# Scores and a filter layer as pairs of 64-row products on the two halves of the array

## What was changed

The keys lose their zero padding: one copy of the 64 channels of a key head lies on the lower 64 partitions and one on the upper. Each product of 128 rows becomes two of 64 rows, one on each half of the array's rows, with half the columns each and each into a bank of its own. The indexer's eight score products become three groups (four tiles of the first queries, then twice two tiles of the second), with both banks of a group rectified after it. The attention of block 1 does the same for its two tiles of a group, with one increment of the semaphore in place of two. The differential attention uses banks 4 and 5 for its two maps; the turned probabilities go to bank 3, so from there on the dense halves rotate over three banks in place of four. The last hidden layer of the filter is computed on both halves of the partitions (its weights are loaded twice, side by side), and the output layer takes one half of the filters' weights from each half of the array. The memsets of the padding go.

```diff
-        hid3 = sb("hid3", [64, T])
+        hid3 = sb("hid3", [P, T])
...
-        bank = [ctx.enter_context(nc.psum_tensor(f"bank{b}", [P, 512], F32)) for b in range(8)]
+        banks = ctx.enter_context(nc.psum_tensor("banks", [P, 8, 512], F32))
+        bank = [banks[:, b, :] for b in range(8)]
...
-        kpad = area(12320, KV_HEADS, 2, T)
+        kboth = area(12320, KV_HEADS, T)
...
-        ikpad = area(15904, 2, T)
+        ikboth = area(15904, T)
...
-        fwo = area(21600, 2048)
+        fwo = area(21600, 2, 512)
...
-        kpad2 = area(7192, 4, 2, T)
+        k2 = area(7192, 4, T)
...
+        def index_tiles(a):
+
+            return ((0, (0, 1, 2, 3), P), (1, (0, 1), T), (1, (2, 3), T))[a]
...
+        def filter_rows(l):
+
+            return P if l == 2 else 64
...
             def dense_bank(job):
-                b = seq["bank"] % 4
+                b = seq["bank"] % seq["banks"]
...
-                    pe.wait_ge(S("filter loaded"), 48)
+                    pe.wait_ge(S("filter loaded"), 64)
...
-                    w, src = fw[0:64, l, :], hidbuf(l - 1)
+                    w, src = flat(fw[0:64, l:4, :]) if l == 2 else fw[0:64, l, :], hidbuf(l - 1)
                 ps = take(6, ("filter", l))
-                mm(ps[0:64, 0:T], w, src).then_inc(S("filter layer"), 1)
+                mm(ps[0:filter_rows(l), 0:T], w, src).then_inc(S("filter layer"), 1)
...
             def index_scores(a):
-                q, t = a // 4, a % 4
-                keys = P * (q + 1)
+
+                q, tiles, keys = index_tiles(a)
                 if a == 0:
                     wait_taken("ik")
-                wait_taken((1, t // 2))
-                ps = take(4 + a if a < 4 else 4 + a % 3, ("index", a))
-                mm(ps[:, 0:2 * keys], iqT[:, t, q * P:q * P + P], ikpad[:, :, 0:keys]).then_inc(S("index scores"), 1)
+                wait_taken((1, 0))
+                wait_taken((1, 1))
+                pss = [take((6 if a == 1 else 4) + side, ("index", a, side)) for side in range(2)]
+                for i, t in enumerate(tiles):
+                    for side in range(2):
+                        rows_of = slice(64 * side, 64 * side + 64)
+                        last = mm(pss[side][:, i * keys:i * keys + keys], iqT[rows_of, t, q * P:q * P + P],
+                                  ikboth[rows_of, 0:keys])
+                last.then_inc(S("index scores"), 1)
 
             dense_split(2, 0, 0)
-            for a in range(4):
-                index_scores(a)
+            index_scores(0)
             dense_split(2, 1, 0)
-            for a in range(4, 7):
-                index_scores(a)
+            index_scores(1)
             q1_stats(0)
             dense_split(3, 0, 0)
-            index_scores(7)
+            index_scores(2)
...
+                pss = [take(4 + side, ("att", a, side)) for side in range(2)]
                 for i in range(2):
-                    ps = take(4 + i, ("att", a, i))
-                    mm(ps[:, 0:2 * keys], qT[:, 2 * g + i, q * P:q * P + P], kpad[:, g, :, 0:keys])\
-                        .then_inc(S("att scores"), 1)
+                    for side in range(2):
+                        rows_of = slice(64 * side, 64 * side + 64)
+                        last = mm(pss[side][:, i * keys:i * keys + keys], qT[rows_of, 2 * g + i, q * P:q * P + P],
+                                  kboth[rows_of, g, 0:keys])
+                last.then_inc(S("att scores"), 1)
...
             def filters(o):
                 for jt in range(2):
+                    pss = [take(4 + 2 * jt + d, ("filter out", o, jt, d)) for d in range(2)]
                     for d in range(2):
-                        ps = take(4 + 2 * jt + d, ("filter out", o, jt, d))
-                        c = o * 1024 + d * 512
-                        mm(ps[:, :], hid3[0:64, jt * P:jt * P + P], fwo[0:64, c:c + 512]).then_inc(S("filter out"), 1)
+                        rows_of = slice(64 * d, 64 * d + 64)
+                        mm(pss[d][:, :], hid3[rows_of, jt * P:jt * P + P], fwo[rows_of, o, :]).then_inc(S("filter out"), 1)
...
             def att2_scores(a):
                 h, q = a // 2, a % 2
                 pe.wait_ge(S("heads roped"), 3 + h // 2)
-                ps = take(4, ("att2", a))
-                mm(ps[:, :], q2[:, h, q * P:q * P + P], kpad2[:, h, :, :]).then_inc(S("att2 scores"), 1)
+                pss = [take(4 + m, ("att2", a, m)) for m in range(2)]
+                for m in range(2):
+                    rows_of = slice(64 * m, 64 * m + 64)
+                    last = mm(pss[m][:, 0:T], q2[rows_of, h, q * P:q * P + P], k2[rows_of, h, :])
+                last.then_inc(S("att2 scores"), 1)
 
             def att2_turn(a):
                 pe.wait_ge(S("probs2"), a + 1)
-                ps = take(5, ("turn2", a))
+                ps = take(3, ("turn2", a))
...
             halves = [(n, h) for n in range(L2 + 6, L2 + 10) for h in range(2)]
+            seq["banks"] = 3
             att2_scores(0)
...
-            turn = seq["bank"] % 4
+            turn = seq["bank"] % 3
...
-                    sp.dma_start(fw[0:64, 2, :], I["filt_w3_2"][0]).then_inc(S("filter loaded"), 16)
+                    for side in range(2):
+                        sp.dma_start(fw[0:64, 2 + side, :], I["filt_w3_2"][0]).then_inc(S("filter loaded"), 16)
...
             def index_relu(a):
                 act.wait_ge(S("index scores"), a + 1)
-                if a >= 2:
-                    act.wait_ge(S("index sums"), a - 1)
-                n = 2 * P * (a // 4 + 1)
-                empty(A(relu[:, a % 2, 0:n], ps(("index", a))[:, 0:n], ACT.Relu), ("index", a))
+                if a:
+                    act.wait_ge(S("index sums"), a)
+                for side in range(2):
+                    empty(A(relu[:, side, :], ps(("index", a, side))[:, :], ACT.Relu), ("index", a, side))
...
-                for i in range(2):
-                    dve.wait_ge(S("att scores"), 2 * a + i + 1)
-                    for half_ in range(2):
-                        j = 2 * half_ + i
-                        ins = X.tensor_tensor_reduce(prob[:, j, 0:keys], ps(("att", a, i))[:, half_ * keys:(half_ + 1) * keys],
+                dve.wait_ge(S("att scores"), a + 1)
+                for side in range(2):
+                    for i in range(2):
+                        j = 2 * side + i
+                        ins = X.tensor_tensor_reduce(prob[:, j, 0:keys], ps(("att", a, side))[:, i * keys:(i + 1) * keys],
                                                      work[:, q, 0:keys], 1.0, FAR, ALU.add, ALU.max, mx[:, j:j + 1])
...
-                    for side in range(2):
-                        sl = slice(64 * side, 64 * side + 64)
-                        ins = X.tensor_tensor(kpad2[sl, 2 * (i - 2):2 * (i - 2) + 2, side, :], pair(rot[sl]), pair(rot2[sl]),
-                                              ALU.add)
-                    ins.then_inc(S("heads roped"), 1)
+                    X.tensor_tensor(k2[:, 2 * (i - 2):2 * (i - 2) + 2, :], pair(rot), pair(rot2), ALU.add)\
+                        .then_inc(S("heads roped"), 1)
...
-                link(X.tensor_reduce(mx[:, 0:2], pair(ps(("att2", a))[:, :]), AX.X, ALU.max))
+                link(X.tensor_reduce(mx[:, 0:2], banks[:, 4:6, 0:T], AX.X, ALU.max))
...
-            G.memset(ikpad, 0.0)
-            G.memset(kpad, 0.0)
...
-            pool.dma_start(fwo[0:64, :], I["filt_w_out_2"][0]).then_inc(S("filter out loaded"), 16)
+            fwo_cols = I["filt_w_out_2"][0].rearrange("h (o d c) -> d h o c", o=2, d=2)
+            for d in range(2):
+                pool.dma_start(fwo[64 * d:64 * d + 64, :, :], fwo_cols[d]).then_inc(S("filter out loaded"), 16)
```

More of the change, by code:

```diff
@@ L249, in two_layers @@
         probT = area(22624, 2, 512)
-        fw = area(23648, 3, 64)
+        fw = area(23648, 4, 64)
         farg = area(21600, 4, T)
@@ L405, in two_layers @@
         bank_of, dense_at, used_at = {}, {}, {}
-        seq = {"bank": 0, "dense": 0}
+        seq = {"bank": 0, "dense": 0, "banks": 4}
         def done(job):
@@ L747, in _ @@
             pe.wait_ge(S("filter hidden"), 3)
-            pe.wait_ge(S("filter out loaded"), 32)
+            pe.wait_ge(S("filter out loaded"), 48)
             filters(0)
@@ L1317, in hidden_sine @@
                 act.wait_ge(S("filter argument"), l + 1)
-                A(hidbuf(l), farg[0:64, 0, :], ACT.Sin).then_inc(S("filter hidden"), 1)
+                A(hidbuf(l), farg[0:filter_rows(l), 0, :], ACT.Sin).then_inc(S("filter hidden"), 1)
             def head_square(i, src, n=512):
@@ L1401, in pad_keys @@
                 for side in range(2):
-                    A(kpad[64 * side:64 * side + 64, g, side, :],
+                    A(kboth[64 * side:64 * side + 64, g, :],
                       knorm[64 * (g % 2):64 * (g % 2) + 64, (g // 2) * T:(g // 2) * T + T], ACT.Copy)\
@@ L1407, in index_relu @@
                 act.wait_ge(S("index scores"), a + 1)
-                if a >= 2:
```

(79 more changed lines are left out.)

## The program it belongs to

```python
# block 1: indexer and attention
rel = jax.nn.relu(jnp.einsum('bqhd,bsd->bqhs', iqc, ik).astype(jnp.float32))          # 8 heads of 64
score = jnp.einsum('bqhs,bqh->bqs', rel, iwc.astype(jnp.float32)) * idx_scale
score = jnp.where(visible, score, -jnp.inf)
_, idx = lax.top_k(score, top_k)
...
s = jnp.einsum('bqgrd,bqkgd->bqgrk', qg, k_sel).astype(jnp.float32) * scale            # 4 x 4 heads of 64
p = jax.nn.softmax(s, axis=-1).astype(v.dtype)
o = jnp.einsum('bqgrk,bqkgd->bqgrd', p, v_sel)
...
# block 2: differential attention, two maps m of 64 a head
s = jnp.einsum('bhmqd,bhmkd->bhmqk', qi, k).astype(jnp.float32) * scale
pr = jax.nn.softmax(s, axis=-1)
a = pr[:, :, 0] - lam * pr[:, :, 1]
...
# block 2: the network of the filter, 64 wide
hid = jnp.sin(fr * (hid @ w2.astype(f32) + b2.astype(f32)))
hid = jnp.sin(fr * (hid @ w3.astype(f32) + b3.astype(f32)))
filt = (hid @ w_out.astype(f32)).reshape(l, HYENA_ORDER, 2, HYENA_WIDTH)
```

## Where the time went without the edit

| what | value |
|---|---|
| time, median of 3 runs | 1180.42 us (1180.17 to 1181.93) |
| span of the profiled execution | 1178.1 us |
| PE busy | 1105.5 us (94%) |
| PE weight loads busy | 787.0 us (67%) |
| VectorE / ScalarE busy | 504.5 us (43%) / 421.9 us (36%) |
| chain that ended last | PE 73%, DMA 21%, VectorE 2%, the rest 1% or less each |
| HBM read | 307.53 MB, 262 GB/s over the span |

### One profiled run, no edit

How to read it: one execution, slowest core, us unless ns; L and a number is a source line. 1 busy time by engine, 2 the same in 40 slices (tenths; PEclk the granted TensorE clock), 3 DMA queues, 4 the chain that set the end, 5 groups by cost and what they waited for, 6 DMA issues and landing times.

```text
span 1178.1 us, 16678 instructions
## 1 busy us (share of the span) xinstructions
PE 1105.5 (94%) x6707; PEld 787.0 (67%) x6707; DVE 504.5 (43%) x996; ACT 421.9 (36%) x805; POOL 16.6 (1%) x29
## 2 busy tenths in 40 slices
PE   8999999999999999999999998999979897889787
PEld 7999988888999999798678886432323232323232
DVE  4778774895666555576975523010101000100010
ACT  4667667844666444674355402000100000000000
POOL 3000000000000000000000010000000000000000
PEclk9999999999999999999999999999999999989999
DMA  8735333343455677254223787799999999999998
GB/s 233 260 129 193 119 126 132 134 153 131 156 206 151 173 184 193 92 200 158 72 82 133 286 357 285 312 428 428 428 427 428 426 429 428 429 427 428 428 423 299
DMA packets 99237, 309.46 MB, mean 263 GB/s; under 512 B 6304, under 2 KB 41384, under 8 KB 87464
## 3 DMA queue, kind: packets, MB, share of 16 engines
q1 hardware_dynamic: 98424, 307.42, 68.0%
q0 software_dynamic: 496, 1.07, 0.4%
q10 hardware_dynamic: 256, 0.10, 0.1%
HBM read 307.53 MB, written 1.05 MB: 262 GB/s over the span
## 4 chain that ended last, share of the span: by engine, by line
PE 73%; DMA 21%; DVE 2%; SPq 1%; ACT 1%; issue 1%; ACTq 0%; DVEq 0%
PE bank L444 72%; DMA ring<-in_w_up 3%; DMA parts_room<-in_w_up 3%; DMA arena<-in_w_up 3%; DMA arena<-in_w_gate 3%; DMA xh<-in_w_gate 3%; DMA ring<-in_w_down 3%; DMA xh<-in_w_down 1%; DMA arena<-in_filt_w 1%; PE bank L682 0%; SPq L1136 0%; DVE parts L1792 0%; DVE roots_room L1764 0%; SPq L1162 0%; DVE hidden_parts L2005 0%
## 5 line engine op out<-in xcount | busy, mean ns | idle before, releaser
L444 PE MATMUL bank<-parts 128*128 128x256 f32 (+1 forms) x2352 | 300.1, 288 | 1.2 <-issue 1.1
L444 PEld LDWEIGHTS bank<-parts 128*128 128x128 f32 x2352 | 288.4, 191 | 15.2 <-issue 12.0
L1362 ACT ACTIVATE parts<-ring 128x512 fp32r<-128x512 f32 x328 | 203.4, 628 | 227.9 <-PE bank L444 216.7
L1792 DVE TENSOR_TENSOR parts<-ring,parts 128x512 fp32r<-128x512 f32 x328 | 218.7, 689 | 121.2 <-ACT parts L1362 119.4
L444 PE MATMUL bank<-hidden_parts,parts 128*128 128x256 f32 x1024 | 164.9, 283 | 0.0
L444 PE MATMUL bank<-arena 128*32 128x512 f32 (+5 forms) x516 | 147.8, 508 | 9.7 <-DMA arena<-in_w_down 3.2
L444 PEld LDWEIGHTS bank<-hidden_parts,parts 128*128 128x128 f32 x1024 | 141.4, 192 | 0.1
L444 PE MATMUL bank<-arena,roots_room 128*32 128x512 f32 x400 | 125.8, 603 | 14.2 <-DMA ring<-in_w_gate 5.5
L2312 DVE TENSOR_TENSOR sqr<-bank,arena 128x512 f32<-128x512 f32 x8 | 5.2, 686 | 266.3 <-ACT arena L1679 266.3
L444 PEld LDWEIGHTS bank<-arena 128*128 128x128 f32 (+3 forms) x516 | 74.5, 193 | 56.7 <-issue 45.2
L444 PE MATMUL bank<-ring,roots_room 128*32 128x512 f32 x224 | 99.3, 605 | 7.2 <-DMA xh<-in_w_up 3.9
(11 more groups left out here) (308 smaller groups left out, 997.5 us busy)
## 6 DMA issues: line engine op xcount, KB each, us to landing
ring<-in_w_in SPq DMA_DIRECT2D x21, 2048.0 KB, 7.9
arena<-in_w_down SPq DMA_DIRECT2D x12, 2048.0 KB, 37.1
arena<-in_w_gate SPq DMA_DIRECT2D x11, 2048.0 KB, 37.3
arena<-in_w_up SPq DMA_DIRECT2D x10, 2048.0 KB, 37.0
ring<-in_w_ff_in SPq DMA_DIRECT2D x8, 2048.0 KB, 7.9
ring<-in_w_ff_out SPq DMA_DIRECT2D x8, 2048.0 KB, 9.0
parts_room<-in_w_up SPq DMA_DIRECT2D x8, 2048.0 KB, 37.1
ring<-in_w_gate SPq DMA_DIRECT2D x7, 2048.0 KB, 34.2
```

Source lines behind the costliest of these rows:

```text
L444: return nc.tensor.matmul(o, lhsT=l, rhs=r, start=first, stop=last)
L1362: A(w_part[0][:, p % PIECES], piece_of(n, p), ACT.Copy).then_inc(S("pieces rounded"), 1)
L1792: X.tensor_tensor(w_part[1][:, p % PIECES], piece_of(n, p), w_part[0][:, p % PIECES].bitcast(F32), ALU.subtract).then_inc(S("pieces split" ...
```

## Forecast, written ahead of the run

TensorE was taken to bound every touched stretch, the expert weights' stream from 784 us. Gains of 9.3 us less 0.6 (load) and 2.1 (banks) left 6.6 us: 1174.0 us, likely 1170.5 to 1179.5, chance of faster 0.80.

## Measured

About level: a run takes 0.31% more time than it did.

The changed kernel takes 1184.44 us (median of 7 runs, 1183.13 to 1189.06) against 1181.27 us for the kernel before beside it (7 runs, 1180.17 to 1183.03): a ratio of 1.0031, 95% interval 1.0019 to 1.0044. The medians are 3.2 us apart (3.7 us by the ratio), and the changed kernel is the slower one, where 6.6 us of gain were forecast and 1179.5 us was the upper end of the range.

A forecast was written before the change was run, and what follows sets the result against it.

The forecast's parts named there:

- That two products of 64 rows run at the same time on the two halves of the array: All touched products, 32.8 us: two row halves were assumed to overlap as column strips do, taking half away, 16.4 us.
- How much of it reaches the end of each stage: Of the saving, 3.2 us was to remain in attention 1, 2.3 in attention 2, 3.3 in the filter, 0.5 in the indexer.
- The cost of three banks: Convolution's branch projection: its third half, ready at 669.4 us, waits for a bank VectorE empties by about 671.5; cost 2.1 us.
- The indexer: Indexer scores: only 0.5 us gained, because the next head statistics wait until both banks of the second group are rectified.
- The fourth load at the start: Ahead of the first layer: a fourth filter load adds one issue, costing 0.59 us (0.6 in the sum).
- The rival named as the strongest: Touched products: halves do not overlap, columns run in sequence, only new waits remain, 1184 us; slower had a chance of 0.08.
- what is saved on TensorE reaches the end: Up to 784 us: a microsecond saved on TensorE starts the expert weights' stream earlier and should reach the end.

## Review

### Why the prediction was wrong

The changed kernel is 3.2 us slower mainly because of the three banks: the wait for a bank that they bring, and the clock that falls behind it, cost 4.0 us in one stage. A second wait of the same kind, in the indexer, cost 2.0 us, and the pairs of 64 rows won 2.9 us in the other stages where 8.8 us were forecast. These stage times are read between transposes on TensorE that every kernel here has, in one profiled execution of each kernel.

**That two products of 64 rows run at the same time on the two halves of the array** was assumed from column strips in the expert stage, and it was right. The filter's output layer went from 7.4 us to 4.0 us of TensorE. The Trainium skill says the same (TensorE: Matmul & The Clock Gate, Part 3: small products placed on different tiles of the array run concurrently); this trace agrees, with those 4.0 us. That the time halves everywhere was wrong: all touched products together went from 32.8 to 20.4 us, 12.4 us less and not 16.4 us. A lone pair, as in the second attention, starts its successor 0.63 us after itself where the one padded product took 0.86 us (no run here isolates why); the filter's groups of eight records come nearer to half, 1.99 us for 3.70 us.

**How much of it reaches the end of each stage** was put far too high, and this is the largest error in the sum. The forecast let 3.2 us through in the first attention, 3.3 us in the filter, 2.3 us in the second attention; the trace gives 1.6, 1.2 and 0.1 us. Two things took the rest. The first is waits. Behind the first of the filter's two groups of products TensorE waits 1.70 us for VectorE, which still splits the recurrence's output, so that of this group's saving nothing is left and the stage keeps only 1.2 us of the other's 1.7 us; after each of the four wide groups of the first attention it waits 0.19 us for ScalarE's copy of the turned probabilities; in three of the eight cycles of the second attention its wait for ScalarE grew from 0.40 to 0.63 us, as the forecast had it. The second is on TensorE itself. In the first cycle of the second attention nothing is waited for, yet the 0.23 us that the pair saves do not appear: the pair starts 0.09 us later behind the transposes, and the eight products behind it take 0.11 us longer, 4.08 us in all for 4.11 us. In the first attention a narrow group with its transposes takes 1.61 us, 1.55 us before; the 1.6 us won there are those of the four wide groups, 0.40 us each. So the step that failed is half the time for every group and nothing lost beside it; why the neighbours of a pair take longer, no run isolates.

**The cost of three banks** was mis-sized too, and it is the main cause of the slowdown. The forecast found the wait, at the right place and of the right length: the third half of the branch projection needs the bank that VectorE has not emptied, 2.1 us forecast and 2.10 us measured. It stopped there. Behind the wait TensorE's clock fell from 2.4 to 1.2 GHz (granted clock 0.50 at 672 to 674 us) and the next half took 5.44 us, where its neighbours take 3.46 us. The stage lost 4.0 us. Three banks alone, put into the old kernel, made it 1.0035 times as slow (1.0022 to 1.0048), as much as the whole change with its 1.0031; four banks again in the changed kernel brought it from 1184.4 us to 1180.8 us, level with the old one (1.0003, 0.9990 to 1.0016). With the wait filled by idle products the stage lost 2.3 us in place of 4.0 us in the profiled execution, the clock staying up, though the kernel as a whole stayed 1.0033 times as slow as the old one.

**The indexer** was to gain 0.5 us, with the wait for a bank of the grouped scores already counted in. The wait was there, 1.69 us, and the clock fell behind it: the next half-unit took 7.47 us in place of 6.00 us and the stage lost 2.0 us. This fall came in one execution of three: in two other kernels with the same wait (four banks again; the other wait filled) the clock stayed at 1.00 and the stage lost 0.5 us. With the group moved to a bank that is free, the stage took 1.3 us less than before the change, and the kernel 1182.0 us, level with the old one (1.0001, 0.9990 to 1.0013) though its three banks still cost 4.0 us.

**The fourth load at the start** was to cost 0.6 us. The filter's first product started at 20.93 us, 20.87 us before, and at 21.3 us in two of the experiments: 0.1 to 0.4 us.

**The sum.** Gains of 2.9 us against losses of 4.0 and 2.0 us leave the kernel 3.1 us behind when the router's first transpose is reached, where the forecast had it 6.6 us ahead. Of these 9.7 us the three gains make 5.9, the indexer 2.5 and the banks 1.9, less the 0.6 us of the load, of which nothing is left at the first transpose here (39.2 us in both). That 3.2 us also separate the medians is partly chance: the two profiled executions differ by 4.1 us, 1.2 us of them in the experts, where no run isolates a cause. The rival named as the strongest, halves that do not overlap, gave about the right time (1184 us) by luck, for a wrong reason. The forecast also took it that what is saved on TensorE reaches the end, and that is not borne out. Without both waits the stages ahead of the router are 4.2 us shorter than in the old kernel, yet that kernel measured 1.0006 (0.9993 to 1.0019); the same with one more filler product in the router measured 0.9982 (0.9970 to 0.9993), but in its profiled execution the stage of that product was no shorter (27.7 us for 27.4 us). In the profiled execution of the first of the two, 1.8 us went at the start and 1.9 us in the router, where the clock fell, and 1.2 us in the experts. Why it fell there is not settled.

### What to carry to other kernels

When small products become cheaper by taking more banks, count the banks at every place where they rotate afterwards: a rotation that is one bank short can turn the overlap that an earlier stage got for free into a wait. Price a wait of TensorE of about 2 us at up to twice its length, because the work behind it may run at half the clock: here 2.10 us cost 4.0 to 4.1 us in each of three kernels, 1.69 us cost 3.2 us in one and no more than itself in two. And before crediting a saving on an engine that never waits, look at how late its suppliers finish at each hand-over, and whether the products beside the changed ones start as soon as before: here 4.2 of 12.4 us came through the stages even with both new waits taken away.

### What was not expected of the hardware

The clock fell behind waits as short as 1.69 and 2.10 us, but not behind each. Behind the 2.10 us wait it fell in all three kernels that kept it unfilled. The indexer's 1.69 us wait cost the clock in one execution (0.55 and 0.60 in the windows behind it) and not in two others (1.00). A wait of 1.70 us ahead of the first merged product (231 to 233 us) left the clock at 1.00 in all six kernels with the pairs. The profiled executions of five of the six experiments also lost clock at 20 to 28 us, where the one with three banks alone has the same code up to there as the kernel before, whose profiled execution kept it. Executions of one kernel differ by as much as this change is worth (29 runs of the old kernel beside the experiments: 1179.5 to 1184.9 us), and a stretch of the trace says more about a cause than the median does.
